# Stick-breaking attention of the prompt: the keep of every second unit on VectorE, the scan in place in SBUF, all copies of turned weights on ScalarE

## What was changed

VectorE makes the keep of every even unit as `1 - take`; ScalarE makes that of odd units as before, but both write it into the row `left` in SBUF, where the scan then runs in place. Both wait until the row's place has been read. A score waits for the take (and, where ScalarE makes it, the keep) four units earlier, not for the scan. ScalarE makes all copies of turned blocks. The column of ones is gone.

```diff
@@ tensor
                 if n >= Z:
-                    pe.wait_ge(s_scan, n - Z + 1)
+                    pe.wait_ge(s_take, n - Z + 1)
+                    if by_act(n - Z):
+                        kept(pe, n - Z)
...
                 pe.wait_ge(s_a, n + 1)
                 if n >= 2:
-                    turned_out(pe, n - 2)
+                    pe.wait_ge(s_aT, n - 1)
...
+        def by_act(n):
+            return n % 2 == 1
...
+        def region_free(eng, n):
+            over = last_reader(n)
+            if over is not None:
+                eng.wait_ge(s_a, over + 1)
@@ scalar
-                act.activation(p_z[n % Z][:, 0:w], p_z[n % Z][:, 0:w], ACT.Sigmoid, scale=-(HD ** -0.5),
-                               bias=bias[:, 1, h:h + 1]).then_inc(s_keep, 1)
+                if by_act(n):
+                    buf, at = left_of(t, lo)
+                    region_free(act, n)
+                    act.activation(buf[:, hh, at:at + w], p_z[n % Z][:, 0:w], ACT.Sigmoid, scale=-(HD ** -0.5),
+                                   bias=bias[:, 1, h:h + 1]).then_inc(s_keep[0], 1)
...
                 for hh in range(2):
-                    if m >= LT and not by_dve(2 * (m - LT) + hh):
+                    if m >= LT:
                         turned(2 * (m - LT) + hh)
@@ vector
+            def keep(n):
+                pr, t, j, hh = units[n]
+                lo, hi = keys(t, j)
+                w = (hi - lo) * P
+                buf, at = left_of(t, lo)
+                dve.wait_ge(s_take, n + 1)
+                region_free(dve, n)
+                dve.tensor_scalar(buf[:, hh, at:at + w], take[:, n % A, 0:w], -1.0, 1.0, ALU.mult, ALU.add).then_inc(s_keep[1], 1)
...
-                dve.wait_ge(s_keep, n + 1)
+                kept(dve, n)
                 if j > 0:
                     dve.wait_ge(s_scan, n - 1)
-                over = last_reader(n)
-                if over is not None:
-                    dve.wait_ge(s_a, over + 1)
-                dve.tensor_tensor_scan(buf[:, hh, at:at + w][:, ::-1], p_z[n % Z][:, 0:w][:, ::-1],
-                                       one[:, 0:1].to_broadcast([P, w]), buf[:, hh, at + w:at + w + 1],
-                                       ALU.mult, ALU.bypass).then_inc(s_scan, 1)
+                there = buf[:, hh, at:at + w][:, ::-1]
+                dve.tensor_tensor_scan(there, there, there, buf[:, hh, at + w:at + w + 1], ALU.mult, ALU.bypass).then_inc(s_scan, 1)
...
                 for hh in range(2):
-                    if LT <= m < N // 2 + LT and by_dve(2 * (m - LT) + hh):
-                        turned(2 * (m - LT) + hh)
+                    if m < N // 2 and not by_act(2 * m + hh):
+                        keep(2 * m + hh)
                 for hh in range(2):
                     if m < N // 2:
                         scan(2 * m + hh)
```

More of the change, by code:

```diff
@@ L815, in stage_b @@
         bias = sb("bias", [P, 2, H0])
-        one = sb("one", [P, 1])
         qk = sb("qk", [P, CRING, 2, 3, CW_], F32R)
@@ L830, in stage_b @@
         s_v = [sem(f"v_in{i}") for i in range(CHUNKS)]
-        s_z, s_take, s_keep, s_scan, s_a = (sem(n) for n in ("scored", "take", "keep", "scanned", "weighed"))
-        s_at, s_aT, s_av, s_o = sem("a_turned"), [sem("aT_by_act"), sem("aT_by_dve")], sem("pair_times_v"), sem("o_ready")
+        s_z, s_take, s_scan, s_a = (sem(n) for n in ("scored", "take", "scanned", "weighed"))
+        s_keep = [sem("keep_by_act"), sem("keep_by_dve")]
+        s_at, s_aT, s_av, s_o = sem("a_turned"), sem("aT_ready"), sem("pair_times_v"), sem("o_ready")
         s_oo = [sem(f"o_stored{i}") for i in range(2)]
@@ L864, in last_reader, with kept @@
             return max(over, default=None)
[L866 to L872, removed]
-            else:
-                eng.wait_ge(s_aT[0], n + 1 - done)
+        def by_act(n):
+            return n % 2 == 1
+        def kept(eng, n):
+            done = (n + 1) // 2
+            if by_act(n):
+                eng.wait_ge(s_keep[0], done)
+            else:
+                eng.wait_ge(s_keep[1], n + 1 - done)
+        def region_free(eng, n):
+            over = last_reader(n)
+            if over is not None:
+                eng.wait_ge(s_a, over + 1)
         def load_qk(eng, pr, c, hh):
@@ L969, in times_v @@
                 half = pr * CHUNKS + t // KB
-                turned_out(pe, 2 * m)
-                turned_out(pe, 2 * m + 1)
+                pe.wait_ge(s_aT, 2 * m + 2)
                 if pr == 0 and j == 0 and t % KB == 0:
@@ L1020, in turned @@
                 act.activation(aT[:, n % A, 0:hi - lo, :], p_a[n % 2][:, 0:(hi - lo) * P].rearrange("p (q i) -> p q i", i=P),
-                               ACT.Copy).then_inc(s_aT[0], 1)
+                               ACT.Copy).then_inc(s_aT, 1)
             for m in range(N // 2 + LT):
@@ L1036, in _ @@
             dve.tensor_scalar(bias[:, 1, :], bias[:, 0, :], -1.0, None, ALU.mult).then_inc(s_cast, 1)
-            dve.wait_ge(s_set, 3)
+            dve.wait_ge(s_set, 2)
+            def keep(n):
[6 more added lines that the diff above has]
+                dve.tensor_scalar(buf[:, hh, at:at + w], take[:, n % A, 0:w], -1.0, 1.0, ALU.mult, ALU.add).then_inc(s_keep[1], 1)
             def scan(n):
@@ L1083, in _ @@
         def _(pool):
-            pool.memset(one[:, :], 1.0).then_inc(s_set, 1)
             pool.memset(left[:, :, END:END + 1], 1.0).then_inc(s_set, 1)
```

## What the kernel has to compute

```python
z = jnp.einsum('bqhd,bkhd->bhqk', q, k) / math.sqrt(SB_HEAD_DIM) + bias
mask = k_pos[None, :] < q_pos[:, None]
log_keep = jnp.where(mask, jax.nn.log_sigmoid(-z), 0.0)
suffix = lax.cumsum(log_keep, axis=3, reverse=True) - log_keep
a = jnp.where(mask, jnp.exp(jax.nn.log_sigmoid(z) + suffix), 0.0)
return jnp.einsum('bhqk,bkhd->bqhd', a, v)
```

## Where the time went without the edit

| | us |
|---|---|
| median of three runs | 3113.25 (3109.99 to 3114.04) |
| span of the profiled execution | 3116.5 |
| first take to last product of stage B | 653.1 to 1106 |
| of 100 us of stage B (860 to 960): TensorE matmul busy | 99.21 |
| weight loads of TensorE | 80.49 |
| ScalarE | 93.70 |
| VectorE | 87.51 |
| GpSimd | 66.87 |
| granted TensorE clock there | 1.00 |

### Its profile

How to read it: one execution, slowest core, us unless ns; L and a number is a source line. 1 busy time by engine, 2 the same in 40 slices (tenths; PEclk the granted TensorE clock), 3 DMA queues, 4 the chain that set the end, 5 groups by cost and what they waited for, 6 DMA issues and landing times. The chain is left out here.

```text
span 3116.5 us, 56439 instructions
## 1 busy us (share of the span) xinstructions
PE 2900.7 (93%) x21173; PEld 2496.3 (80%) x21173; DVE 1579.3 (51%) x2503; ACT 1204.9 (39%) x2961; POOL 771.7 (25%) x1153
## 2 busy tenths in 40 slices
PE   8999999979999989999699999999976999887999
PEld 6787899958878867755599999998966888775866
DVE  5562134058888954321356555561126777765252
ACT  6421111169999944422311212111224666653000
POOL 2330000046666632222000000000024665641020
PEclk9999999989999989999799999999988999998999
DMA  4443111182440157899511212212234556535233
GB/s 146 128 142 109 41 49 42 55 200 70 100 99 23 38 183 231 252 328 310 181 62 62 82 62 74 70 62 66 83 107 109 134 140 156 133 105 169 95 110 123
DMA packets 402586, 368.81 MB, mean 118 GB/s; under 512 B 83108, under 2 KB 326769, under 8 KB 397189
## 3 DMA queue, kind: packets, MB, share of 16 engines
q1 hardware_dynamic: 386489, 329.96, 35.8%
q0 software_dynamic: 10240, 33.56, 3.3%
q10 hardware_dynamic: 5616, 2.08, 0.4%
HBM read 250.86 MB, written 114.84 MB: 117 GB/s over the span
## 5 line engine op out<-in xcount | busy, mean ns | idle before, releaser
L1876 PE MATMUL D_ps_y<-D_xT_hi,D_w_hi 128*128 128x416 f32 x1280 | 453.5, 354 | 10.1 <-DVE D_xT_lo L2081 10.1
L1877 PE MATMUL D_ps_y<-D_xT_lo,D_w_hi 128*128 128x416 f32 x1280 | 449.5, 351 | 0.0
L1878 PE MATMUL D_ps_y<-D_xT_hi,D_w_lo 128*128 128x416 f32 x1280 | 449.0, 351 | 0.0
L1050 DVE TENSOR_TENSOR_SCAN B_left<-B_ps_z,B_left,B_one 128x512 f32<-128x512 f32 (+3 forms) x272 | 289.9, 1111 | 19.2 <-ACT B_ps_z L1011 16.9
L1098 POOL TENSOR_TENSOR B_a<-B_take,B_left 128x512 f32<-128x512 f32 (+3 forms) x272 | 256.1, 959 | 140.9 <-PE B_ps_a L963 81.3
L1876 PEld LDWEIGHTS D_ps_y<-D_xT_hi,D_w_hi 128*128 128x128 f32 x1280 | 240.8, 188 | 12.9 <-issue 10.2
L1878 PEld LDWEIGHTS D_ps_y<-D_xT_hi,D_w_lo 128*128 128x128 f32 x1280 | 240.9, 188 | 3.2
L1877 PEld LDWEIGHTS D_ps_y<-D_xT_lo,D_w_hi 128*128 128x128 f32 x1280 | 241.5, 189 | 2.0
L1009 ACT ACTIVATE B_take<-B_ps_z,B_bias 128x512 f32<-128x512 f32 (+3 forms) x320 | 209.0, 653 | 25.1 <-PE B_ps_z L953 18.0
L948 PE MATMUL B_ps_z<-B_qk 128*128 128x128 f32 (+3 forms) x928 | 192.1, 339 | 21.5 <-DVE B_bias L1036 20.8
L1011 ACT ACTIVATE B_ps_z<-B_ps_z,B_bias 128x512 f32<-128x512 f32 (+3 forms) x320 | 201.4, 630 | 0.0
(11 more groups left out here) (452 smaller groups left out, 6563.7 us busy)
## 6 DMA issues: line engine op xcount, KB each, us to landing
scratch_strips<-D_out SPq DMA_DIRECT2D x32, 1040.0 KB, 4.7
scratch_turned<-A_turned SPq DMA_DIRECT2D x64, 256.0 KB, 3.0
D_w_raw<-in_w_in_odd SPq DMA_DIRECT2D x32, 512.0 KB, 5.9
B_qk<-scratch_turned SPq DMA_DIRECT2D x30, 384.0 KB, 11.5
scratch_mixT<-A_gate SPq DMA_DIRECT2D x8, 1040.0 KB, 3.9
D_xT_lo<-scratch_xT SPq DMA_DIRECT2D x5, 1664.0 KB, 16.0
A_x<-in_x_prompt SPq DMA_DIRECT2D x16, 512.0 KB, 4.2
C_pg_held<-in_cache_k SPq DMA_DIRECT2D x32, 256.0 KB, 3.5
```

The source lines that it names most:

```text
L1050: dve.tensor_tensor_scan(buf[:, hh, at:at + w][:, ::-1], p_z[n % Z][:, 0:w][:, ::-1], one[:, 0:1].to_broadcast([P, w]), buf[:, hh, at + w: ...
L1876: pe.matmul(dst, w_hi[:, slot, k, :], xT_hi[:, k, cols], start=(k == 0), stop=False)
L1877: pe.matmul(dst, w_hi[:, slot, k, :], xT_lo[:, k, cols], start=False, stop=False)
L1878: mm = pe.matmul(dst, w_lo[:, slot, k, :], xT_hi[:, k, cols], start=False, stop=(k == KC - 1))
```

## Timing with the edit

Slower: a run takes 4.9% more time than it did.

The changed kernel takes 3265.1 us (median of four runs, 3263.34 to 3269.45), the kernel before beside it 3113.64 us: a ratio of 1.0487, with a 95% interval from 1.0471 to 1.0504. It is 151.5 us slower.

The account below looks back on a forecast made before the run. TensorE was taken to bound the prompt-attention stage; half of its 18.2 us of waiting in 380 was to return, 9 us there and 11 us over the stage, giving 3102 us, range 3088 to 3117, with 0.60 for faster.

Parts of the forecast that it names:

- Its load stays: VectorE in the prompt-attention stage: loses 42.4 us of full copies, gains keeps estimated at 38 us, scans 1278 against 1268 ns.
- The prediction's strongest other side: Scans and keeps reading SBUF beside GpSimd take 0.1 us longer each, VectorE leads, kernel near 3130 us; slower given 0.12.
- VectorE loses copies and gains keeps, about even: VectorE, prompt-attention stage: 42.4 us of full copies go, as many keeps as ScalarE loses come, 0.4 us each, 38 us.
- Half of 18.2 us back: TensorE waits 18.2 us in 380 for other engines; half returns, 9 us there, 11 us in the prompt-attention stage.
- the pauses called "issue": Fixed pauses at switches between kinds of matmul, 52.7 of 70.9 us of weight-load idle time in 380 us.
- the relief of ScalarE: ScalarE, prompt-attention stage: some 32 operations or 22 us less of its roughly 94% load, so no longer a second limit.

## Review

### Why the prediction was wrong

**The main cause.** The prediction was 3102 us, a gain of 11, and the kernel lost 151.5. Moving the keep to SBUF gave VectorE's scan two operands in SBUF; before, one of the two was in PSUM (the keep) and one in SBUF (a repeated column of ones, whose values the scan ignores). In the new form the scan and GpSimd's product, which reads and writes SBUF, take turns instead of running side by side. The mean full scan (512 columns) went from 1268 to 1550 ns, the untouched product from 1093 to 1546, VectorE was busy for 590 of the attention stage's 603 us, and the stage ended 147 us later. With only the second, ignored operand of the scan taken from PSUM (and scores waiting for the scan) the kernel took 3119.5 us, 1.0008 of before; with that operand a single column in SBUF, and the scores as in the changed kernel, it took 3263.13 us. With the changed kernel's scans, keeps and scores and GpSimd's product cut to 128 columns it took 3114.01 us, so the loss hangs on the product beside the scan and not on VectorE's work or the earlier scores.

The Trainium skill, "SBUF — State Buffer", section "SBUF: two separate sides", says that VectorE and GpSimd share one pair of SBUF ports as an exclusive lock, held for a whole instruction, and that VectorE needs it with two SBUF inputs or in a two-port mode. The traces agree but for a short overlap at the end: full products, 1.09 us long undisturbed, ended 0.88 to 0.92 us after a scan inside which they had started, and scans, 1.25 us long, 1.08 to 1.09 us after such a product.

**"Its load stays": the step that failed.** VectorE was to lose its copies and gain as many keeps, with scans as long as before, so that its load stayed. The new work was priced from other stages: a scan in SBUF of 1278 ns, and a keep of some 400 ns. These durations are right where no product is under way: in the changed kernel a full scan that started outside a product took 1.25 to 1.29 us, and a full keep (only five of 112) 0.40 to 0.43. Among the products they took 1550 and 1077 ns in the mean of 720 to 1240 us, and VectorE's busy time in the stage rose from 401 us of 455 to 590 of 603. Where the prices come from, GpSimd had no such work. This is GpSimd in the kernel before, 1207 to 1338 us, where the scan of 1278 ns runs:

```profile
L1227 POOL DMA_DIRECT2D C_pg_new<-in_cache_k x14 | 7.8, 554 | 42.9 <-issue 33.1 <-PE C_ps_k L1346 7.4 <-PE C_ps_k L1355 2.4
...
L1698 POOL TENSOR_TENSOR C_rstd<-C_ms,C_half 128x1 f32<-128x1 f32 x5 | 3.1, 629 | 0.4
```

and this is GpSimd from 1630 to 2300 us, in whose stage the keep's price was taken:

```profile
L2134 POOL MEMSET D_ext<- 128x128 f32 x1 | 0.2, 205 | 605.1 <-DVE D_rows_s L2047 605.1
```

In the stage that the change touches, GpSimd was busy for 301 of 455 us, nearly all of it with products. The other stages' rows couldn't show what the new forms cost beside it.

**The prediction's strongest other side** named the right neighbours: scans and keeps in SBUF lengthened by GpSimd, 0.1 us each, 3130 us. It was mis-sized, because it took the cost for a slowdown of each instruction and not for waiting out the other: a full scan grew by 0.28 us, a full keep by 0.6 (1077 against 466 in the run with the PSUM operand), and the full product by 0.45, in the mean and in one chain. In the sum itself, the cost of reading SBUF beside GpSimd stood at nothing.

**VectorE loses copies and gains keeps, about even:** this was right as work, and not the cause. With VectorE making the same keeps into PSUM at 677 ns, busy at 96%, the kernel took 3115.21 us, 0.999 of before (0.9976 to 1.0004). In the same run ScalarE made all copies, so these are not the cause either.

**Half of 18.2 us back:** the gain, half of TensorE's waiting in 380 us, failed too, apart from the contention: three kernels without the loss (the scan's second operand in PSUM; keeps in PSUM and the scan reading them there; GpSimd's product cut to 128 columns) end the stage with the output copy at 1111.6, 1109.4 and 1109.1 us, against 1110.7 before. The runs fit the reading that TensorE's pace is the limit: with keeps and scan in PSUM ScalarE fell from 93.70 to 89.02 us of 100, VectorE rose to 95.98, and the time stayed. But the 18.2 us were got by taking the pauses called "issue" from all idle time of weight loads; of these only 1.9 + 0.7 + 4.7 = 7.3 us named another engine. With keeps and scan in PSUM, 27.3 + 5.5 + 22.3 + 12.0 us of idle time less 20.4 + 0.5 + 21.9 + 8.1 of "issue" leave 16.2, of which 5.8 name an engine. So there was little to win, and the relief of ScalarE won none of it that can be told from noise.

**How the loss divides** is shown in part. The scan in SBUF alone, in the kernel before, took 3215.4 us, 1.0313 of before: about 98 of the 151 us. The other 54 came with the keep on VectorE, the copies and the earlier scores; since copies and a keep in PSUM together cost nothing, and the earlier scores cost nothing with the short product, the keep in SBUF, which waits for products (1077 ns), is the likely one. That is not shown: no run adds this keep alone to the scan in its two-operand form.

### What to carry to other kernels

Before an operand of a VectorE instruction moves from PSUM to SBUF, count the instruction's SBUF operands, ignored and repeated ones too (not a scan's starting value), and look what GpSimd does at that time: two of them beside a GpSimd product mean taking turns. A duration read from another stage holds only if the neighbours there do the same; when an instruction that the change doesn't touch grows (here the product, 1093 to 1546 ns), look for a resource that it shares with one that the change does touch. Idle time that a relieved engine could give back is the part for which the view names an engine (here 7.3 us and not 18.2), and even that may not come back.

### What the runs showed of the hardware

- An ignored second operand matters as much as a used one: with the same scan and result, 1267 ns with it in PSUM and 1562 with one repeated column in SBUF, both beside products.
- One operand in SBUF and one in PSUM let the scan and GpSimd's product run side by side, whichever of the two is in SBUF: 1268 and 1267 ns, products 1093 and 1124.
- The keep of 512 elements from SBUF to SBUF took about 460 ns, from SBUF to PSUM 677; once per pair of units the first, beside scans with one operand in SBUF, cost the kernel nothing measurable.
- In the changed kernel, where TensorE waited, its granted clock was 0.93 to 0.97 of full speed in the means of three stretches of 100 us (760 to 1060 us), where it had been 1.00 before the change.
